# Other PSUM banks in two attention mixers, and two copies placed ahead of an exponential

## What was changed

In the last layer's mixer the passes for the sequence alone write banks 6 and 7 (second chunk) and 0 and 1 (last chunk), and before they start they wait for the copies of the LEAD pass of the chunk before. That mixer's scores from job 7 on, and the two mixed pairs that are turned after step 13, use banks 4 and 5 where they used 0 and 1. In the first layer's mixer ScalarE's copies of the last chunk's TRAIL columns move from behind step 21 into it, between the probabilities' copy and the exponentials.

```diff
--- before.py
+++ after.py
@@ -245,7 +245,7 @@
 
     if l == 0:
         return 0 if j >= 19 and j % 2 else 2
-    return 2 if j < 7 else 0
+    return 2 if j < 7 else 4
 
 
 def build(nc, a, out):
@@ -487,6 +487,9 @@
             return int(s["kind"] == "ffn" and s["l"] == DEPTH - 1)
 
         def wide_bank(s, c, st, i):
+            if not wide_tiles(s, c, 1 - st):
+
+                return (6, 0)[c == s["chunks"] - 1] + i
             return 4 * st + (i if s["tw"] == 4 else c % 2)
 
         def xt_bank(s, st, k):
@@ -701,7 +704,10 @@
                             pe.wait_ge(xhi_ready, s["xs0"][st] + u // 2 + 1)
                     if u == 0 and c >= 1:
                         back = 1 if s["tw"] == 4 else 2
-                        if c >= back:
+                        if not wide_tiles(s, c, LEAD):
+
+                            pe.wait_ge(chunk_taken, LEAD4 + TAKEN[s["i"], c - 1, LEAD])
+                        elif c >= back:
                             pe.wait_ge(chunk_taken, LEAD4 + TAKEN[s["i"], c - back, st])
                     here = steps_in(s, c, 4 * st + u)
                     for kk in range(2):
@@ -1019,6 +1025,9 @@
                     elif b == 0:
 
                         pe.wait_ge(chunk_taken, LEAD4 + TAKEN[s["i"], s["chunks"] - 1, LEAD])
+                    elif b == 4:
+
+                        pe.wait_ge(chunk_taken, LEAD4 + TAKEN[s["i"], s["chunks"] - 2, TRAIL])
                     keys = (0, 512) if t < 2 else (256, 512)
                     for m in range(2):
                         part = slice(64 * m, 64 * m + 64)
@@ -1117,8 +1126,8 @@
                     elif j == 13:
                         pe.wait_ge(mix_ready, n["mix"] + 1)
                         pe.wait_ge(exp_ready, J0[l] + 12)
-                        mix_transposes2(LEAD, 1, 0)
-                        mix_transposes2(LEAD, 2, 1)
+                        mix_transposes2(LEAD, 1, 4)
+                        mix_transposes2(LEAD, 2, 5)
 
             pe.wait_ge(ident_landed, 16)
             for s in SUBS:
@@ -1413,9 +1422,8 @@
                             heads_turned(s, j)
                         split_hi(s["u_wide"] + 4 * c + 4 + u)
                         for j in here[-1:]:
-                            step2(s, j, turned=True)
-                if s["tt"] == 4:
-                    proj_out(s, s["chunks"] - 1, TRAIL)
+                            last = s["tt"] == 4 and (c, u) == (s["chunks"] - 1, 3)
+                            step2(s, j, turned=True, columns=c if last else None)
 
             def wide(s):
                 if s["kind"] == "mix":
@@ -1583,7 +1591,7 @@
                     nc.scalar.copy(qT[:, hg % 2, 0:P * s["tt"]], bank(7, 0, P * s["tt"]))
                     nc.scalar.copy(kT[:, hg % 2, :], bank(6)).then_inc(qkT_copied, 1)
 
-            def step2(s, j, turned=False):
+            def step2(s, j, turned=False, columns=None):
                 l = s["l"]
                 jobs = jobs_of(s)
                 jj = J0[l]
@@ -1625,6 +1633,8 @@
 
                 if 0 <= j - 2 < len(jobs):
                     prob_out(j - 2)
+                if columns is not None:
+                    proj_out(s, columns, TRAIL)
                 if j < len(jobs):
                     exponentials(j)
 
@@ -1664,7 +1674,7 @@
                     step2(s, 13)
                     proj_out(s, s["chunks"] - 1, TRAIL)
                     act.wait_ge(tr_ready, tr + 2)
-                    mix_out2(s, LEAD, 2, 1)
+                    mix_out2(s, LEAD, 2, 5)
                     act.wait_ge(mixT_dve, dve_out + 1)
                     share_hi(s, 0, LEAD)
                     share_hi(s, 1, LEAD)
@@ -2422,7 +2432,7 @@
                     whole(s)
                     step2(s, 13)
                     dve.wait_ge(tr_ready, tr + 1)
-                    mix_out2(s, LEAD, 1, 0)
+                    mix_out2(s, LEAD, 1, 4)
                     share_lo(s, 0, LEAD)
                     share_lo(s, 1, LEAD)
                     gmlp_norm(s, (0, 1))
```

## What the kernel has to compute

```python
uv, qb, qc, kb, vb, kc, vc = split(adaln(x) @ w_in[l])        # 2560 columns, the same for the context h
o_a = chunk_gmlp(uv, ...)                                     # u * (w_s @ rmsnorm(v) + b_s), after a GELU
o_b = diff_softmax(rope(qb), [kb_h, rope(kb)], [vb_h, vb])    # 4 heads, w = softmax(s0) - lam * softmax(s1)
o_c = swa_latent(rope(qc), rope(kc), vc, kc_h, vc_h, sink)    # 4 heads, window of 128 keys and the context
x = x + gate * rmsnorm(concat(o_a, o_b, o_c) @ w_out[l])
# the context gets its own o_a, o_b, o_c in layer 0; in the last layer only its keys and values are used
```

## Where the time went without the edit

| | |
|---|---|
| time, median of 3 runs | 2432.71 us (2430.73 to 2434.38) |
| time of the profiled execution | 2432.88 us |
| its span | 2430.7 us |
| TensorE (PE) busy | 2347.0 us, 97% |
| VectorE (DVE) busy | 1430.3 us, 59% |
| ScalarE (ACT) busy | 1023.7 us, 42% |
| GpSimd (POOL) busy | 167.3 us, 7% |
| granted TensorE clock, mean | 0.988; 9 tenths or more in every slice of 60.8 us but slice 20 (8 tenths) |

### Its profile

How to read it: one execution, slowest core, us unless ns; L and a number is a source line. 1 busy time by engine, 2 the same in 40 slices (tenths; PEclk the granted TensorE clock), 3 DMA queues, 4 the chain that set the end, 5 groups by cost and what they waited for, 6 DMA issues and landing times. The chain is left out here.

```text
span 2430.7 us, 28789 instructions
## 1 busy us (share of the span) xinstructions
PE 2347.0 (97%) x10848; PEld 1897.7 (78%) x10848; DVE 1430.3 (59%) x2157; ACT 1023.7 (42%) x1766; POOL 167.3 (7%) x205
## 2 busy tenths in 40 slices
PE   8999999999999999999989999999999999998998
PEld 6877778777878888877677888887888887766777
DVE  5677775777676733455647764337754346356445
ACT  6555456544542223345545222235222234455444
POOL 1200003000000000032100000001000001401000
PEclk9999999999999999999989999999999999999999
DMA  6556774377545522332114554222654232312554
GB/s 219 177 199 243 264 257 160 111 280 256 180 168 191 182 95 79 104 104 70 52 35 139 207 178 170 96 87 91 226 179 137 87 106 77 122 61 82 200 186 139
DMA packets 119881, 364.31 MB, mean 150 GB/s; under 512 B 12225, under 2 KB 12865, under 8 KB 119745
## 3 DMA queue, kind: packets, MB, share of 16 engines
q1 hardware_dynamic: 117488, 355.62, 42.5%
q0 software_dynamic: 2256, 6.86, 0.9%
HBM read 361.35 MB, written 1.09 MB: 149 GB/s over the span
## 5 line engine op out<-in xcount | busy, mean ns | idle before, releaser
L1713 DVE TENSOR_TENSOR wlo<-raw,whi 128x1024 fp32r<-128x1024 f32 x524 | 644.0, 1233 | 508.6 <-ACT whi L1152 502.4
L1152 ACT CAST whi<-raw 128x1024 fp32r<-128x1024 f32 x524 | 549.7, 1053 | 585.1 <-PE ps L618 568.0
L618 PE MATMUL ps<-whi,xhi 128*128 128x512 f32 x1136 | 465.5, 410 | 26.7 <-ACT fbuf L1182 14.4
L618 PE MATMUL ps<-wlo,xhi 128*128 128x512 f32 x1136 | 449.1, 395 | 0.0
L618 PE MATMUL ps<-whi,ahi 128*128 128x512 f32 x952 | 376.1, 395 | 4.0 <-DVE wlo L1713 3.3
L618 PE MATMUL ps<-xhi,whi 128*128 128x512 f32 x960 | 375.5, 391 | 1.4 <-DVE hid L2042 1.4
L618 PE MATMUL ps<-xlo,whi 128*128 128x512 f32 x960 | 373.7, 389 | 0.0
L618 PE MATMUL ps<-xhi,wlo 128*128 128x512 f32 x960 | 373.5, 389 | 0.0
L618 PE MATMUL ps<-wlo,ahi 128*128 128x512 f32 x952 | 373.3, 392 | 0.0
L618 PE MATMUL ps<-whi,xlo 128*128 128x512 f32 x1136 | 337.9, 393 | 0.0
L618 PE MATMUL ps<-whi,alo 128*128 128x512 f32 x952 | 278.2, 391 | 0.0
(11 more groups left out here) (169 smaller groups left out, 1669.2 us busy)
## 6 DMA issues: line engine op xcount, KB each, us to landing
raw<-in_w SPq DMA_DIRECT2D x524, 512.0 KB, 3.4
mraw<-in_w_mod SPq DMA_DIRECT2D x144, 512.0 KB, 4.8
grow<-gains POOLq DMA_DIRECT2D x11, 512.0 KB, 7.4
x<-in_x SPq DMA_DIRECT2D x2, 512.0 KB, 5.3
x<-in_ctx SPq DMA_DIRECT2D x1, 1024.0 KB, 5.7
out<-x SPq DMA_DIRECT2D x2, 512.0 KB, 2.6
rmask<-in_rmask SPq DMA_DIRECT2D x1, 768.0 KB, 5.2
ws<-in_ws POOLq DMA_DIRECT2D x2, 256.0 KB, 6.9
```

The costliest lines, as they stand in the source:

```text
L618: return nc.tensor.matmul(o, lhsT, rhs, start=start, stop=stop, skip_group_check=True)
L1152: nc.scalar.copy(whi[:, slot, :], raw[:, slot, :]).then_inc(hi_done, 1)
L1713: nc.vector.tensor_tensor(wlo[:, slot, :], raw[:, slot, :], whi[:, slot, :].bitcast(F32), ALU.subtract).then_inc(w_split, 1)
```

## A guess before measuring

With TensorE busy 97% of the span, only its short gaps waiting for PSUM banks could return: 2.2 + 2.6 + 2.6 = 7.4 us, from 2432.7 to 2425.3, less half a microsecond of gain: predicted 2425.8 us, range 2423.0 to 2429.0.

## Timing with the edit

Run time stayed within half a per cent, down by 0.42%.

The changed kernel takes 2421.34 us (median of 6 runs, 2420.12 to 2422.48) against 2432.62 us before (6 runs, 2430.34 to 2434.38): a ratio of 0.9958, 95% interval 0.9948 to 0.9968. It is 11.3 us faster where 6.9 us had been forecast. Timed a second time, beside other runs of before, it took 2423.38 us against 2433.46 us, a ratio of 0.9960 (0.9948 to 0.9973), which is 10.1 us.

A forecast was written before the change was run, and what follows sets the result against it.

The forecast's parts named there:

- TensorE's three waits for ScalarE's copies: Both mixers: gaps of 2.20 and 2.58 us in the second and 3.18 us in the first should come off.
- the two copies fit: First mixer: copies of 1.06 us fit ScalarE's idle 1.08 us ahead of the exponentials, delaying nothing.
- the first mixer's term: First mixer's end: transposes start near 1216.0 instead of 1218.75; VectorE's mask waited 2.64 us, so about 2.6 us gained.
- the way to end slower: Changed spacing costs TensorE's clock in another slice as in slice 20, about 12 us, for 2437 us; chance of slower 0.04.
- The second mixer's term: Second mixer, passes for the sequence alone: with other banks both gaps come off the end, 4.8 us.
- half a microsecond was taken off the whole sum: Whole sum: half a microsecond off for gaps partly coming back in the chain from scores through exponentials to values.
- the rotation of the first heads: Second mixer: GpSimd's rotation ends at 2100.97 us, heads turned at 2103.70; 2.2 us earlier leaves about half a microsecond.

## Afterwards

### Why the prediction was wrong

**The direction and the mechanism of the waits were right.** The forecast had TensorE's three waits for ScalarE's copies (2.20, 2.58 and 3.18 us) come off. They went: none is left of the first two, 0.30 us of the third. It had the two copies fit into 1.08 us of ScalarE's idle time ahead of an exponential; they do.

**The step that failed was the size of the first mixer's term.** The forecast held that the change could return only the gaps in which TensorE waits, and put this term at 2.6 us, the idle time of VectorE ahead of the last job's mask. With this mixer's part alone (the two copies moved ahead of the exponentials, no bank changed) the end of the mixer, from the maximum of the scores of the last job but one to the second scaling of rows for the next network, 68.76 us in a trace of before, became 6.0 us shorter, and so it did in the changed kernel's second trace; in its first trace 3.0 us. What the sum put at nothing is TensorE's clock. After the 3.18 us of standing still, the granted clock was 0.50 over 5.5 us and 0.60 over the next 4.6 us, that is mostly the lower of its two levels, 1.2 and 2.4 GHz, and the matmuls of the gMLP took 3.62 instead of 1.95 us. At the last job's mask this came to 2.7 us (the maxima of the last two jobs are 4.3 us apart instead of 7.0), so the number 2.6 was right there, but by luck: VectorE's idle time came from the low clock and not from the wait, since it was gone too when the wait was kept and the clock was not lost (below). A second fall followed near 1240 us in all four traces of kernels that have this wait, and in one of four traces of kernels in which it is gone or filled. Between the two traces of the changed kernel it makes 3.0 us (65.76 against 62.79), and nothing in the forecast stood for it.

**This is the main cause of the measured outcome, and it was measured by itself.** With the wait kept and filled with 24 repeated transposes, so that nothing can start earlier by the order of work, the kernel took 2426.9 us against 2433.5 us, 6.6 us less (interval 3.9 to 8.3), where the whole change brought 10.1 to 11.3. In the trace the end of its first mixer is as fast as in the changed kernel's second trace (62.81 and 62.79 us, against 68.76 before). There the wait itself cost nothing; VectorE's own work would have covered it. The clock behind it cost everything. How much of this a typical execution of the changed kernel gets back is less certain: with the first mixer's part alone the median of 11 runs fell by only 3.7 us (1.9 to 6.3), between the 3.0 and the 6.0 us of the traces. The Trainium skill (TensorE: Matmul & The Clock Gate, "What's actually happening") says that the clock is gated by how busy TensorE has recently been; the runs agree, with full clock in 1215 to 1232 us when the wait is filled and 0.70 when it is not.

The forecast had used the low clock, the digit 8 in slice 20 of the clock row, only as the way to end slower. It was the other way round: that low clock was part of the price of the wait about to be removed. It was also read too low, since the granted clock of that slice is 0.86, which leaves 8.5 us of clock missing and not 12.

**The second mixer's term was nearly right, too high by a wait that it overlooked.** Gross it was 4.8 us, and half a microsecond was taken off the whole sum. By the distances between VectorE's maxima of the scores, the waits gave 2.3 us at the second chunk and 2.8 us at the last one. About 1.2 us were given back: GpSimd rotates the last keys only after the very copies that TensorE no longer waits for, and its last addition took 1.50 us instead of 0.46, so TensorE stood 1.00 us ahead of the turning of the heads. The forecast checked the rotation of the first heads, where it found half a microsecond to spare (0.1 us in the changed kernel's trace, still no wait), and not this one. Left over are 3.9 us in the changed kernel's second trace (157.01 against 160.88 us, from the last scaling of rows ahead of this mixer to the first behind it) and 5.4 us in its first (155.47 us), in which the clock fell once less. The median of 11 runs with the new banks alone fell by 3.3 us (1.7 to 5.8). That a removed wait can be paid back by the clock is shown by the kernel in which only the second chunk's pass went to other banks: a wait of 2.2 us came off, but the clock fell twice in that mixer instead of once; the same distance became only 1.2 us shorter in the trace, and the median was 2431.66 against 2432.15 us, no difference clear of noise.

**The range was too narrow at its lower end** (2423.0, measured 2421.3 and 2423.4). The two terms by the second trace, 6.0 and 3.9 us, make 9.9 us of the 10.1 measured beside it. Of the 11.3 us of the first measurement, 8.4 us lie in these two places by its trace. The spans of the first trace of before and of the changed kernel differ by 10.4 us, and 1.7 of these lie ahead of the first mixer's end, where the change moves nothing and the eight traces differ by up to 6.4 us. By their medians the two parts alone add up to 7.0 us, which is close to the forecast's sum, and that agreement too is luck: the first part brought more than its term and the second less (3.7 for 2.6, 3.3 for 4.8). Over the runs the mean granted clock rose from 0.9895 (33 runs) to 0.9915 (6 runs), which is 25.5 against 20.6 us of full clock missing.

Open: what decides in which executions the second fall near 1240 us comes; whether the two parts together bring more than the 7.0 us that their medians add up to; and why the kernels with the second mixer's part alone, or its second chunk alone, ran at a lower mean clock (0.9882 and 0.9875) than the kernel before and the changed one. That the rotation's longer addition is due to the VectorE operation beside it was argued from their overlap and not tried.

### What to carry to other kernels

Price a wait of TensorE at its idle time and at the granted clock behind it: look at the durations of the same matmuls a few microseconds later, and if they are near double, the wait costs that as well, even where another engine would have covered the idle time. This holds where TensorE sets the pace: a fall of the clock near 1290 us, in every trace where the first mixer's wait is gone or filled, cost no time. Where the wait can't be moved, filling it with work that changes nothing is a cheap test of that price, and here it brought 6.6 us where the whole change brought 10.1 to 11.3. For each wait taken away, follow all who hang on the same copy, since one of them (here the rotation) can become the next wait.

### What the runs showed of the hardware that was not expected

- A kernel with 24 transposes more was 6.6 us faster: with them in a wait of 3.2 us the granted clock behind it was 1.00 instead of 0.70 over 17 us.
- A single fall of the clock cost 1.5 us of time in the second mixer (157.01 us with one, 155.47 us with none, in two traces of one kernel) and 3.0 us at the end of the first (65.76 against 62.79 us). One near 1290 us cost nothing that shows: the 771 us behind the first mixer repeat within 0.1 us with it and without it. Where the falls come differs from execution to execution. The 33 runs of before spread over 2428.75 to 2435.42 us, which is more than either part of the change brought by itself.
- A GpSimd addition of 128x128 elements showed 1.50 us beside a VectorE operation with two SBUF inputs, in both traces of the changed kernel and in that of the second mixer's part alone; in the kernel before it showed 0.46 us, with VectorE idle.
